# Cached keys turned by VectorE's 32x32 block transposes and scored with block-diagonal queries, in a one-core MLA and expert decoder step

**Profile.** One profiled execution on the slowest core, in us unless ns is written; L12 is line 12 of the kernel. 1 busy time (PEld: TensorE's weight loads), 2 busy tenths in 40 slices (PEclk: granted clock), 3 DMA queues, 4 the chain that ended last, 5 costly groups with the idle time before them and its releaser, 6 DMA issues.

```text
span 1323.4 us, 15435 instructions
## 1 busy us (share of the span) xinstructions
PE 1260.4 (95%) x6339; PEld 606.7 (46%) x6339; DVE 328.1 (25%) x591; ACT 159.9 (12%) x305; POOL 84.9 (6%) x110
## 2 busy tenths in 40 slices
PE   5999999999799999999999999999999999999996
PEld 3757756663534434343434434343443434343431
DVE  2334446452302112121221212122211212122122
ACT  2214422111111000010100000010100001010001
POOL 4185500000000000000000000000000000000000
PEclk9989999899599999999999999999999999999988
DMA  9247660254457999999999999999999999999991
GB/s 310 81 139 229 193 223 32 85 232 177 191 246 287 394 417 430 423 431 428 428 426 430 428 428 428 428 428 428 429 428 428 428 428 428 429 429 428 429 408 34
DMA packets 50346, 447.62 MB, mean 338 GB/s; under 512 B 5258, under 2 KB 15030, under 8 KB 25605
## 3 DMA queue, kind: packets, MB, share of 16 engines
q1 hardware_dynamic: 43639, 427.36, 77.8%
q0 software_dynamic: 5632, 18.88, 4.6%
q10 hardware_dynamic: 1046, 0.97, 0.2%
HBM read 445.74 MB, written 1.68 MB: 338 GB/s over the span
## 4 chain that ended last, share of the span: by engine, by line
PE 76%; DMA 16%; DVE 4%; ACT 2%; issue 1%; SPq 1%; ACTq 0%; DVEq 0%
PE ps L942 19%; PE ps L997 17%; DMA arena<-in_w_gate_up 15%; PE ps L900 11%; PE ps L776 5%; PE ps L1009 2%; PE ps L605 2%; PE ps L749 2%; DVE arena L1648 2%; PE ps L1018 1%; PE ps L492 1%; PE ps L623 1%; PE ps L1014 1%; PE ps L538 1%; PE ps L646 1%
## 5 line engine op out<-in xcount | busy, mean ns | idle before, releaser
L942 PE MATMUL ps<-arena 128*64 128x512 f32 x2048 | 450.1, 594 | 10.5 <-DVE arena L1648 6.4
L942 PEld LDWEIGHTS ps<-arena 128*64 128x64 f32 x2048 | 155.3, 137 | 293.2 <-issue 292.9
L997 PE MATMUL ps<-arena 128*64 128x512 f32 x1024 | 226.0, 599 | 4.8 <-ACT arena L1043 4.8
L1043 ACT ACTIVATE arena<-ps 128x512 f32<-128x512 f32 (+9 forms) x170 | 96.0, 582 | 533.8 <-PE ps L997 212.4
L900 PE MATMUL ps<-arena 128*128 128x128 f32 (+1 forms) x768 | 142.7, 318 | 1.3 <-DVE arena L1604 1.3
L997 PEld LDWEIGHTS ps<-arena 128*64 128x64 f32 x1024 | 74.7, 138 | 145.8 <-issue 145.3
L900 PEld LDWEIGHTS ps<-arena 128*128 128x128 f32 (+1 forms) x768 | 109.0, 195 | 44.2 <-issue 15.5
L1625 DVE TENSOR_SCALAR arena<-ps 128x512 f32<-128x512 f32 x32 | 22.1, 692 | 391.5 <-PE ps L942 391.5
L1645 DVE TENSOR_TENSOR arena<-arena,ps 64x512 f32<-64x512 f32 x16 | 10.9, 680 | 270.8 <-PE ps L1014 270.8
L1217 ACT ACTIVATE arena<-arena 128x512 f32<-128x512 f32 x32 | 20.2, 630 | 467.5 <-DVE arena L1625 467.5
L776 PE MATMUL ps<-arena 128*128 128x280 f32 x256 | 66.1, 414 | 0.0
(11 more groups left out here) (286 smaller groups left out, 777.9 us busy)
## 6 DMA issues: line engine op xcount, KB each, us to landing
arena<-in_w_gate_up SPq DMA_DIRECT2D x128, 2048.0 KB, 14.3
arena<-in_w_down SPq DMA_DIRECT2D x64, 2048.0 KB, 14.8
arena<-in_w_in SPq DMA_DIRECT2D x8, 1024.0 KB, 9.3
arena<-in_w_out SPq DMA_DIRECT2D x2, 2048.0 KB, 11.6
arena<-in_w_in SPq DMA_DIRECT2D x2, 1088.0 KB, 13.1
arena<-in_w_in SPq DMA_DIRECT2D x1, 2048.0 KB, 24.3
arena<-in_consts SPq DMA_DIRECT2D x1, 1104.0 KB, 8.7
arena<-in_w_uq SPq DMA_DIRECT2D x1, 768.0 KB, 15.6
```

The lines of the kernel that those rows point to most:

```text
L942: m = mm(ps[SL * e:SL * e + SL, b, :], xg[:, 2 * c + kk, SL * e:SL * e + SL], w[e][:, kk, b, :], start=(c == 0 and kk == 0), stop=(c == 3 ...
L997: m = mm(ps[SL * e:SL * e + SL, u, :], hidT[:, 4 * c + kk, SL * e:SL * e + SL], w[e][:, kk, u, :], start=(c == 0 and kk == 0), stop=(c == ...
L1043: return act.activation(out, in_, ACT.Copy)
```

**Starting point.**

| | us |
|---|---|
| median of 3 runs | 1322.05 |
| runs | 1322.05, 4458.85, 1320.26 |
| span of the profiled execution, first to last instruction | 1323.4 |
| PE / DVE / ACT / POOL busy in it | 1260.4 / 328.1 / 159.9 / 84.9 |
| granted TensorE clock, mean over the span | 0.972 |

**Reference program.**

```python
# per running sequence b: 8 heads, 2048 cached rows of 256 latent and 32 rotary values
past = (cache_ckv[l][page_table].reshape(Bd, n_pages * PAGE_SIZE, KV_RANK),
        cache_krope[l][page_table].reshape(Bd, n_pages * PAGE_SIZE, ROPE_DIM))

def mla_attend_sample(q_lat, q_rope, ckv_new, kr_new, ckv_past, kr_past):
    s_past = (einsum('bqhc,bkc->bhqk', q_lat, ckv_past)
              + einsum('bqhr,bkr->bhqk', q_rope, kr_past))
    s_new = (einsum('bqhc,bkc->bhqk', q_lat, ckv_new)
             + einsum('bqhr,bkr->bhqk', q_rope, kr_new))
    s = concatenate([s_past, s_new], axis=-1) * ATTN_SCALE
    p = softmax(s, axis=-1)
    return (einsum('bhqk,bkc->bqhc', p[..., :P], ckv_past)
            + einsum('bhqk,bkc->bqhc', p[..., P:], ckv_new))
```

**Modification.** Two gathers fetch a sequence, with 16 consecutive cached rows per partition in place of 4. VectorE turns the keys in 32x32 blocks within each quarter of the partitions, SBUF to SBUF, in two halves (the second with the rotary keys). A score matmul takes one 32-wide block of the latents (or the rotary keys), so that four groups of 32 rows of keys stand on the partitions at once; the queries are laid out block-diagonally (4 groups x 8 heads = 32 columns), and scores come as 128 columns rather than 512. The queries are repeated over the partitions by TensorE and masked by VectorE once for all sequences. Probabilities are turned by matmuls with masked identities. Scores, turned probabilities and outputs each get two PSUM banks, and the loops are unrolled. GpSimd makes the two sets of identities; the zeroing of the padded queries goes.

```diff
-        keysT = at(sample0, 2 * PAST).rearrange("p (t k) -> p t k", t=2)
-        kropeT = at(sample0 + 2 * PAST, 512)
+        keysT = at(sample0, 2 * PAST).rearrange("p (j t r) -> p j t r", j=8, t=16)
+        kropeT = at(sample0 + 2 * PAST, 512).rearrange("p (t r) -> p t r", t=16)
...
-        cache_c_rows = a["cache_ckv"].rearrange("l n (q i) c -> (l n q) (i c)", i=4)
+        cache_c_rows = a["cache_ckv"].rearrange("l n (q i) c -> (l n q) (i c)", i=16)
...
# GpSimd
             def start_cache(b):
                 u = b % NBUF
-                for s in range(4):
-                    off = bass.IndirectOffsetOnAxis(ap=idx[:, 4 * b + s:4 * b + s + 1], axis=0)
-                    pool.indirect_dma_start(cache_c[u][:, 4 * C * s:4 * C * s + 4 * C], None, cache_c_rows, off
-                                            ).then_inc(in_cache[u], 16)
-                    pool.indirect_dma_start(cache_r[u][:, 4 * R * s:4 * R * s + 4 * R], None, cache_r_rows, off
-                                            ).then_inc(in_cache[u], 16)
+                off = bass.IndirectOffsetOnAxis(ap=idx[:, b:b + 1], axis=0)
+                pool.indirect_dma_start(cache_c[u], None, cache_c_rows, off).then_inc(in_cache[u], 16)
+                pool.indirect_dma_start(cache_r[u], None, cache_r_rows, off).then_inc(in_cache[u], 16)
...
# TensorE, once
+            pe.wait_ge(ql_ready, 1)
+            pe.wait_ge(pool_made, 6)
+            for j in range(KD):
+                m = mm(ps[:, 6, 64 * j:64 * j + 64], ident_rep[:, j % 4, :, :], qL[:, j // 4, :, :], start=True, stop=True)
+            m.then_inc(pe_spread, 1)
...
# TensorE, per sequence (turn_latents, turn_rope and the old score, turn_probs and batch go)
+            def score(b, half):
+                pe.wait_ge(keys_turned, 2 * b + half + 1)
+                if half == 0 and b == 0:
+                    pe.wait_ge(q_spread, 9)
+                if half == 0 and b >= 2:
+                    pe.wait_ge(e_ready, b - 1)
+                for j in range(4 * half, 4 + 5 * half):
+                    for i in range(4):
+                        tile = kropeT[:, 4 * i:4 * i + 4, :] if j == 8 else keysT[:, j, 4 * i:4 * i + 4, :]
+                        m = mm(ps[32 * i:32 * i + 32, b % 2, 0:P], q_diag[:, j, b, :, :], tile,
+                               start=(j == 0), stop=(j == 8), skip_group_check=True)
+                m.then_inc(s_done if half else s_half, 1)
+
+            def turn_probs(b):
+                ...
+                pe.wait_ge(e_ready, b + 1)
+                if b >= 2:
+                    pe.wait_ge(pt_ready, b - 1)
+                for i in range(4):
+                    for g in range(4):
+                        m = mm(ps[32 * g:32 * g + 32, 2 + b % 2, P * i:P * i + P], probs_s[:, 32 * i:32 * i + 32],
+                               ident_of[:, g, :], start=True, stop=True, skip_group_check=True)
+                m.then_inc(pe_pt, 1)
...
+            for b in range(NB):
+                score(b, 0)
+                if b:
+                    turn_probs(b - 1)
+                score(b, 1)
+                if b:
+                    weigh(b - 1)
+            turn_probs(NB - 1)
+            weigh(NB - 1)
...
# VectorE, per sequence (the copies of turned keys and of a sequence's queries go)
+            def turn_keys(b, half):
+                u = b % NBUF
+                if half == 0:
+                    dve.wait_ge(in_cache[u], 32 * (b // NBUF + 1))
+                if b:
+                    dve.wait_ge(s_done if half else s_half, b)
+                source = cache_c[u].rearrange("p (t j e) -> p j t e", t=PAGES, j=8)
+                turn = dve.transpose(keysT[:, 4 * half:4 * half + 4, :, :], source[:, 4 * half:4 * half + 4, :, :])
+                if half:
+                    turn = dve.transpose(kropeT, cache_r[u].rearrange("p (t e) -> p t e", t=PAGES))
+                turn.then_inc(keys_turned, 1)
+
+            turn_keys(0, 0)
+            turn_keys(0, 1)
+            for b in range(NB):
+                if b + 1 < NB:
+                    turn_keys(b + 1, 0)
+                maxima(b)
+                if b + 1 < NB:
+                    turn_keys(b + 1, 1)
```

More of the change, by code:

```diff
@@ L57 @@
 FRONT = (("rope", T), ("rope0", T), ("fold", P), ("fold_hi", P), ("mask1", 2 * P), ("mask2", LP), ("invcnt", G * 16),
-         ("diag", NB * H), ("headsel", H), ("mod32", 1), ("block", 4))
+         ("diag", NB * H), ("headsel", H), ("mod8", 1), ("block", 4), ("rows_of", 4), ("page_of", PAGES))
 for _name, _n in FRONT + (("ident", P), ("slot_of", P), ("expert_of", NP), ("before", P), ("iota", PASSES * SL), ("valid", NT)):
@@ L100, in build @@
         o_part = at(cache0 + NBUF * PAGES * (C + R), NB * C).rearrange("p (b c) -> p b c", b=NB)
+        ident_rep = at(cache0 + NBUF * PAGES * (C + R), 4 * P).rearrange("p (j g e) -> p j g e", j=4, g=4)
         assert cache0 + NBUF * PAGES * (C + R) + NB * C <= ring0 + NSLOT * SLOT
@@ L140, in build @@
         small2 = at(take(64), 64)
-        idx = at(take(NB * 4), NB * 4).bitcast(U32)
-        pt = at(take(NB * PAGES), NB * PAGES).bitcast(I32)
+        idx = at(take(NB), NB).bitcast(U32)
+        pt0 = take(NB * PAGES)
+        pt = at(pt0, NB * PAGES).bitcast(I32)
         stats = at(take(2 * NB), 2 * NB).rearrange("p (k b) -> p k b", k=2)
@@ L156, in build @@
         pooled = at(start, G * T).rearrange("p (g t) -> p g t", g=G)
[L157 to L160, removed]
+        qL = at(take(CT * H * NB), CT * H * NB).rearrange("p (k h b) -> p k h b", k=CT, h=H)
+        qR = at(take(H * NB), H * NB).rearrange("p (h b) -> p h b", h=H)
+        q_diag = at(take(9 * NB * 32), 9 * NB * 32).rearrange("p (j b g h) -> p j b g h", j=9, b=NB, g=4)
+        ident_of = at(take(4 * P), 4 * P).rearrange("p (g n) -> p g n", g=4)
         probs0 = take(2 * 512)
@@ L166, in build @@
         sig = at(sig0, 2 * T).rearrange("p (k t) -> p k t", k=2)
-        probs_s, probsT_s = at(probs0, 512), at(probs0 + 512, 512)
+        probs_s, probsT_s = at(probs0, P), at(probs0 + 512, 512)
         pool_a = at(probsT0, LP)
@@ L233, in build @@
         out_small, out_y = sem("out_small"), sem("out_y")
-        ones_ready, kr_weights, uq_weights, zeros_ready, idx_ready = (
-            sem(n) for n in ("ones_ready", "kr_weights", "uq_weights", "zeros_ready", "idx_ready"))
+        ones_ready, kr_weights, uq_weights, pool_made, idx_ready = (
+            sem(n) for n in ("ones_ready", "kr_weights", "uq_weights", "pool_made", "idx_ready"))
         dve_step, act_step, pool_step = sem("dve_step"), sem("act_step"), sem("pool_step")
@@ L254, in build @@
         pe_ql, ql_ready = sem("pe_ql"), sem("ql_ready")
-        pe_kt, kt_act, kt_dve, q_batch, s_done, s_max, e_ready = (
-            sem(n) for n in ("pe_kt", "kt_act", "kt_dve", "q_batch", "s_done", "s_max", "e_ready"))
+        keys_turned, q_spread, pe_spread, s_half, s_done, s_max, e_ready = (
+            sem(n) for n in ("keys_turned", "q_spread", "pe_spread", "s_half", "s_done", "s_max", "e_ready"))
         pe_pt, pt_ready, pv_done, o_ready = (sem(n) for n in ("pe_pt", "pt_ready", "pv_done", "o_ready"))
@@ L275, in build @@
         slot_free = [sem(f"slot_free{c}") for c in range(NSLOT)]
-        x_zero, sum_kept = sem("x_zero"), sem("sum_kept")
+        x_zero = sem("x_zero")
         pick_ready, pickg_ready, pe_gather, xg_ready = (
@@ L432, in _ @@
                                    ALU.mult).then_inc(uq_weights, 1)
[L433 to L436, removed]
+            pool.memset(p_ext[:, :, 0:16], 0.0).then_inc(pool_made, 1)
+            pool.memset(qT[:, :, T:TQ], 0.0).then_inc(pool_made, 1)
             pool.wait_ge(pe_p, G)
+            for j in range(4):
+                m = pool.tensor_copy(ident_rep[:, j, :, :], ident[:, R * j:R * j + R].unsqueeze(1).to_broadcast([P, 4, R]))
+                m.then_inc(pool_made, 1)
+            for g in range(4):
+                pool.tensor_scalar(ident_of[:, g, :], ident, const["rows_of"][:, g:g + 1], None, ALU.mult
+                                   ).then_inc(pool_made, 1)
             start_cache(2)
@@ L443, in _ @@
             pool.wait_ge(p_prompt, G)
-            pool.wait_ge(zeros_ready, 4)
+            pool.wait_ge(pool_made, 2)
             for g in range(G):
@@ L562, in _ @@
             pe.wait_ge(q_ready, H)
-            pe.wait_ge(zeros_ready, 4)
+            pe.wait_ge(pool_made, 2)
             for h in range(H):
@@ L587, in _ @@
             pe.wait_ge(prow_ready, 1)
-            pe.wait_ge(ql_ready, 3)
+            pe.wait_ge(ql_ready, 2)
+            pe.wait_ge(q_spread, 9)
             for t in range(NT):
@@ L596, in _ @@
             pe.wait_ge(cout_ready, 3)
-            def turn_latents(b, u, s):
-                for i in range(4):
[L603 to L624, removed]
+            def score(b, half):
+                pe.wait_ge(keys_turned, 2 * b + half + 1)
+                if half == 0 and b == 0:
+                    pe.wait_ge(q_spread, 9)
```

(143 more changed lines are left out.)

16 lines of the change are left out of this document (7 added, 9 removed).

**Outcome.** New time over old: 0.9951, so close to no change.

| | before | after |
|---|---|---|
| median of 10 runs, us | 1321.31 | 1315.20 |
| lowest of them, us | 1317.99 | 1312.58 |
| ratio to the kernel before, 95% interval | | 0.9951, 0.9939 to 0.9963 |
| profiled execution: time / span, us | - / 1323.4 | 1317.34 / 1315.5 |
| PE / DVE / ACT / POOL busy, us | 1260.4 / 328.1 / 159.9 / 84.9 | 1230.5 / 338.7 / 139.5 / 41.8 |

By the medians the kernel is 6.1 us faster, where 17 us were forecast. (One run of the kernel before took 4458.85 us, a disturbed one that the ratio leaves out.)

What follows compares the result with a forecast made beforehand. The prediction took TensorE to bound the old sequence stage, some 92 us, and the gather chain the new one, about 75 us. With what follows moving up, 17 us less gave 1305 us, range 1292 to 1320.

Steps and rivals of the forecast that it cites:

- the mechanism of the new stage: Sequence stage: a load starts only after the weighing three sequences before; this gather chain, 9.3 us a sequence, sets the pace.
- The new stage takes about 75 us: Sequence stage after the change: two sequences take some 18.5 us once the three loaded ahead are used up, about 75 us.
- The load: Gather of one sequence's cache: 2.36 MB at 307 GB/s, about 8 us, 9 with its start.
- The parts given for the 9.5 us: From a gather's landing to the freeing weighing: block turn 2.4, scores 3.7, probabilities 1.7, weighing 1.9 us.
- VectorE needs 2.4 and 3.0 us to turn the two halves of a sequence's keys: VectorE's block transposes: 2048 then 2560 elements per partition at 1.2 ns each, below TensorE's 7.4 us a sequence.
- The forecast's rival: Block transposes run at half pace or worse, VectorE needs over 11 us a sequence, 1326 us; no separate chance given.
- TensorE's work falls from 92 to 59 us: TensorE in the sequence stage: turns go, scores 30 us, probabilities 13, plus weighing; 59 us, 33 less.
- The old stage lasts 92 us and ends near 182: Sequence stage before the change: starts at 90 us, bounded by TensorE, whose instructions there sum to 92.3 us.
- What follows moves up with it, and nothing is added ahead: Behind the sequence stage: the experts' weight streams start on events of the front part, so work moves up; 17 us less.
- A rival that fell: Follow-up theory, not in the prediction: TensorE's clock falling in waits eats gain; filling them gives about 1310 us; no chance given.

**Why the prediction was right or wrong.**

**The direction held, and so did the mechanism of the new stage; the gain was forecast as 17 us and measured as 6.1, as the old stage was taken as longer than it was and what the change adds ahead of it was left out.** The time, 1315.2 us, lay inside the range of 1292 to 1320.

**The main cause.** The change takes the 128x128 key turns off TensorE and moves them to VectorE as 32x32 block transposes. TensorE had been busy for 80.6 of the stage's 85.6 us; afterwards it has 47.0 us of work in it. But the stage still takes 74.1 us, as it is now held by the gathers of sequences 3 to 7. Each reuses one of three buffers and starts only when the weighing three sequences earlier is done, and that weighing is issued behind the next sequence's scores, and the row maxima that it needs behind the next sequence's first transpose, so both stand behind the landing of the next gather. Without those five gathers the kernel took 1290.8 us, a ratio of 0.9751 to the kernel before in place of 0.9951: they take back some 26 us. With the weighing and the maxima moved ahead of the next sequence's scores and transposes, and nothing else changed, it took 1308.3 us, ratio 0.9888: 8 us of the 26 are the program order alone. The other 18 us are not split further by any run.

**What held.**
- *The new stage takes about 75 us.* It took 74.1. The chain was forecast as 9 us for a gather and 9.5 us from its landing to the weighing that frees the next buffer, 18.5 us for two sequences; the trace has 9.1, 9.5 and 18.4. That the two parts met so closely is in part luck. The load was reckoned at 307 GB/s, 7.7 us, and about one for its start; at the 388 GB/s that the queue moved, the 2.36 MB are 6.1 us (an estimate), which leaves 3.0 for start and landing. The parts given for the 9.5 us (2.4, 3.7, 1.7, 1.9) add up to 9.7, with scores and turned probabilities at 52 ns an instruction; right behind a wait they took 60 ns, elsewhere 33, and with TensorE kept busy in the waits the stretch was 8.9 us.
- *VectorE needs 2.4 and 3.0 us to turn the two halves of a sequence's keys.* It needed 2.30 and 2.97 (2.30 and 0.67). The forecast's rival, transposes at half that pace and 1326 us, did not come. The Trainium skill, "Vector Engine (DVE) Microarchitecture Reference", section "The reshape front-end and per-opcode configuration", has the transpose sustain one element per cycle and lane; the trace agrees in so far as a 2048-element transpose of float32 took 1.12 ns an element, no more than the 1024-element addition's 1.19.
- *TensorE's work falls from 92 to 59 us.* It fell further, to 51 by the same sum over groups: 128-column score instructions with 32-wide weights took 42 ns each, not 52. As TensorE no longer sets the stage, that miss moved nothing.

**What failed.**
- *The old stage lasts 92 us and ends near 182.* This step fails the forecast: the 17 us were these 92 less the 75 of the new stage. The old stage began at 90.4 and ended at 176.0, when the prompt's first keys start: 85.6 us. The end near 182 is 90 plus the sum of the busy times of six groups, 92.3 us. Those groups overlap, since the matmuls of one group begin before the last of another has ended, and TensorE's busy time in the window is 80.6. This alone took 6 of the 17 us.
- *What follows moves up with it, and nothing is added ahead.* The spreading of the queries over the partitions, 16 small matmul instructions with a wait for VectorE ahead of them (2.6 and 0.4 us), was in the diff but not in the sum. From the first query projection to the first turn the changed kernel took 31.0 us, the old one 28.5. Five variants of the changed kernel with the same front part took 31.1 to 32.4 us for it in their traces, the spreading 2.5 to 3.7 of them, so the addition is no accident of one execution. The heads behind the stage took 1.6 us more in the changed kernel's trace, 110.7 for 109.1; in the traces of those five variants they took 108.0 to 109.2, so this is a difference between executions and not a cost of the change.
- The sum as it came out, by the two profiled executions: 11.5 less in the stage, 2.5 more ahead of it, 1.0 less before the query projections, 1.6 more in the heads, 0.5 more behind them, 7.9 us less in span. The medians differ by 6.1; single executions lie 5 to 7 us apart within either kernel's ten, and the two that were profiled need not differ by the same.

**What the two halves of the change are worth.** With the new turns and scores but eight gathers a sequence the kernel took 1328.0 us, ratio 1.0042: slower than before the change. GpSimd's issues, 0.95 us each and 0.30 us apart, then take 10 us a sequence, and 10.5 to 12.2 us pass from one landing to the next; before the change the issues were hidden behind the 10.0 us a sequence that TensorE was busy. The fewer and longer gathers are worth 12 us on top of the new turns, and they are what makes the change a gain. With eight gathers the first sequence so loaded was turned 2.7 us after its last issue had ended, with two 6.8 us after, so it is the issues and not the rate of the shorter rows that come last. The prediction did not see this, as it asked only what bytes cost.

**A rival that fell.** TensorE's granted clock was 0.82 over the new stage where it had been 1.00, and 32 instructions right behind a wait took 1.93 us where they otherwise take 1.06. With the waits filled by useless matmuls it was 0.95 and the instructions were short, and the kernel took the same (ratio 0.9958 for 0.9951). VectorE's turns of a sequence took 5.5 us from the landing in either kernel, and TensorE has to wait for their end.

**What to carry to other kernels.**

Read the start and the end of a stage from the trace, by the first instruction of it and of the next; a sum of busy times over groups of pipelined matmuls overstates it. When an engine is relieved, follow the buffers around: from the landing of a load through every engine's program order to the instruction that frees a buffer for the next one, and see which instructions in that circle stand behind the next landing only because they were issued after it. An order that hid one engine's copies while TensorE was the limit can hold back the loads once it no longer is, and changing it on one engine of the circle may bring nothing, as here on TensorE alone (1318.2 us, against 1308.3 on both).

**What the runs showed of the hardware.**

- An indirect gather of 128 rows costs GpSimd 0.94 to 0.95 us whether a row has 4 KB or 16 KB, and 0.30 us lie between two. So fewer, longer rows save GpSimd's time in proportion to the count.
- The gather's queue moved 307 GB/s while it worked with rows of 4 KB and 512 B, and 388 with rows of 16 KB and 2 KB.
- Matmul instructions of 128 columns and 32-wide weights, four groups of columns in turn, took 33 ns each at the full granted clock (1.06 us for 32) and 60 ns (1.93 us) right behind a wait of 7.3 us, in a stretch (116 to 128 us) with a granted clock of 0.72, a mix of its two levels of 1.2 and 2.4 GHz.
